# A hybrid decoder layer on one core: expert queries, choosing and dots of the first tiles placed inside the mixer

## The chip, the core and the metric

The kernel runs on one core of a Trainium2 chip. The core has a matrix engine (TensorE, here PE), three engines for elementwise work (VectorE = DVE, ScalarE = ACT, GpSimd = POOL) and a sync engine (SP); each runs its own instructions in the order in which they stand, and they wait for each other by semaphores. Sixteen DMA engines move data for the queues of SP, ACT and POOL. The metric is the device time of one launch in microseconds (us).

## The reference

One layer over 1024 prompt tokens and 8 sampled sequences of 8 tokens, width 1024, all in float32. A mixer (sliding-window attention of 8 heads beside a gated delta rule of 8 heads) is followed by PEER, which takes 16 experts for each of 8 heads, 128 slots a token, out of 16384 single-neuron experts. A gated term and a last norm close it.

```python
def decoder_layer(h, ...):
    h = h + hybrid_mixer(rmsnorm(h, norm_mix), ...)      # in-projection, attention | delta rule, out-projection
    h = h + peer(rmsnorm(h, norm_ffn), ...)
    gate = sigmoid(rmsnorm(h, norm_ple) @ ple_gate)
    return h + (p_l @ ple_in) * gate

def block(xb):                                            # inside peer
    q = (xb @ wq).reshape(blk, PEER_HEADS, PEER_QDIM)
    s1 = jnp.einsum('thd,hnd->thn', q[..., :half], keys1)
    s2 = jnp.einsum('thd,hnd->thn', q[..., half:], keys2)
    v1, i1 = lax.top_k(s1, PEER_TOPK)
    v2, i2 = lax.top_k(s2, PEER_TOPK)
    cand = v1[..., :, None] + v2[..., None, :]            # 16 x 16 sums a head
    sc, ci = lax.top_k(cand, PEER_TOPK)
    expert = i1[ci // PEER_TOPK] * N_KEYS + i2[ci % PEER_TOPK]
    act = gelu(jnp.einsum('td,thkd->thk', xb, u_tab[expert]))
    return jnp.einsum('thk,thkd->td', softmax(sc) * act, v_tab[expert])
```

## The kernel before, in words

The tokens form nine tiles: tiles 0 to 7 of 128 prompt tokens, and tile 8, the 64 sampled tokens. `mixer_block` takes all nine through the mixer, writes the rows to HBM (`h_after_mixer`) and ends; `peer_block` then begins with fresh on-chip memory.

**Mixer.** `w_in` and `w_out` lie on chip whole, loaded by SP at the start (L179 to L196), while ACT's queue loads small constants (L695 to L708); ACT's first computation on a tile is the sum of squares of its rows, L718. A prompt tile is a chain that goes back and forth between engines: DVE starts at L968; score softmax; a block inverse in six levels, where PE makes a product (L561), DVE or ACT combines it, PE makes another pair (L573, L574) and DVE subtracts it (L1105). After the levels PE computes `heads` (L581) three times, with products of the next tile's queries (L385) put between; DVE waits for the third of them at L1116, then for ACT's squares at L1130. While a tile runs, the next one's projections fill PE's gaps ("ahead"). The sampled tile comes last, alone.

**Expert half.** A line of 176 steps of eight rows: parts u0 to u5, u6, v6, u7, v7, u8, v8 (the last two half as long). For a row of a part u, POOL gathers 128 rows of `peer_u` by an indirect DMA into a ring of six buffers (L1492) and DVE takes 128 dot products with the tokens (`dot`, L1935); for a part v it gathers from `peer_v` and DVE adds the weighted rows up (`accumulate`, L1943). Beside part u(i), the queries (PE, L1530), scores (L1541) and the choosing of 16 out of 128 and 16 out of 256 (DVE, L1844 to L1899, twelve pieces a tile) of tile i+1 are made. For tiles 0 to 5 the sum over `peer_v` is dense: ACT makes one-hot factors for 192 groups (L1711, L1714, L1717), PE multiplies them (L1556), ACT stores the group (L1726), eight of them go to HBM at a time, and PE then multiplies the whole of `peer_v` by them in two passes of 128 blocks (L1569), three tiles a pass. A table (`V_STEPS`) says how many blocks a step takes. Nine gates (`GATES`, one a tile, some 40 matmuls and two norms each) start at the steps of `BEGIN`; one of them lies behind the line.

## Time and profile before

| | |
|---|---|
| device time, median of 3 runs | 4586.28 us (4582.92 to 4589.3) |
| the profiled execution | 4582.22 us, of which the span is 4580.5 us |
| mixer, to the last addition of the sampled tile | 0 to 1414 us |
| expert half | 1419 to 4580.5 us |
| PE busy / DVE busy / ACT busy / POOL busy | 3318.6 / 2918.2 / 1526.9 / 1822.0 us |
| granted TensorE clock, mean | 0.835 |
| DMA | 1041 MB, mean 227 GB/s |

Busy time is the time in which an engine executed something; matmuls overlap and their ends are modelled. A releaser ("<-") is what ended a wait. Records of one line that stand together in time are shown as one row with their count.

### The profile page before, as it was taken

How to read it: one execution, taken by the hardware profiler on the slowest of the kernel's cores; microseconds unless marked ns; L12 is line 12 of the kernel's file. 1: busy time of each engine (PE TensorE's matmuls, PEld its weight loads, DVE VectorE, ACT ScalarE, POOL GpSimd, SP SyncE). 2: the span in 40 equal slices, each digit the busy share in tenths (PEclk: the TensorE clock that was granted, in tenths of full speed). 3: DMA queues.
4: the chain of work that ended last, by engine and by line, in shares of the span. 5: the costliest groups of instructions: out<-in, count | busy, mean ns of one | idle time of the engine just before them, and what ended most of it. 6: DMA issues, size and time to landing. Idle time of an engine off the chain costs nothing.

```text
span 4580.5 us, 45717 instructions
## 1 busy us (share of the span) xinstructions
PE 3318.6 (72%) x15470; PEld 2600.0 (57%) x15470; DVE 2918.2 (64%) x6176; ACT 1526.9 (33%) x3710; POOL 1822.0 (40%) x1471
## 2 busy tenths in 40 slices
...
PEclk9999999999767655556555999999999899999967
...
GB/s 149 6 15 15 15 15 1 15 15 10 13 35 137 253 234 272 298 311 289 307 302 298 370 347 362 346 363 366 357 351 357 378 363 312 310 397 300 290 303 217
DMA packets 394145, 1041.26 MB, mean 227 GB/s; under 512 B 57367, under 2 KB 162359, under 8 KB 390826
## 3 DMA queue, kind: packets, MB, share of 16 engines
...
q1 hardware_dynamic: 179652, 249.53, 15.9%
...
q8 instruction: 134, 2.20, 0.2%
...
HBM read 977.06 MB, written 62.03 MB: 227 GB/s over the span
## 4 chain that ended last, share of the span: by engine, by line
PE 30%; DMA 17%; DVE 10%; POOL 6%; issue 2%; SPq 1%; ACT 1%; DVEq 1%; ACTq 0%; POOLq 0%
PE pbank L1569 23%; DMA expert_rows<-in_peer_u_dram,expert_all 8%; DMA v_blocks<-in_peer_v_dram 8%; POOL expert_rows L1492 6%; DVE expert_rows L1935 3%; PE pbank L1530 3%; PE pbank L1556 2%; PE pbank L1598 2%; DMA c_two<-h_after_mixer 1%; DVE wq_sb L1943 1%; DVE top_idx L1847 0%; DVE top_idx L1854 0%; SPq L1449 0%; DVE onehot L1888 0%; DVE onehot L1884 0%
## 5 line engine op out<-in xcount | busy, mean ns | idle before, releaser
L1492 POOL DMA_INDIRECT expert_rows<-in_peer_u_dram,expert_all x1088 | 1425.9, 1311 | 1004.0 <-DVE dots L1935 687.2
L1935 DVE CUSTOM_DVE_ANT_0 expert_rows<-expert_rows,c_two 128x1024 f32<-128x1024 f32 x1088 | 1295.8, 1224 | 397.3 <-DMA expert_rows<-in_peer_u_dram,expert_all 383.9
L1569 PE MATMUL pbank<-v_blocks,w_chunks 128*128 128x512 f32 x3072 | 1379.4, 606 | 104.2 <-DMA v_blocks<-in_peer_v_dram 101.2
L1569 PEld LDWEIGHTS pbank<-v_blocks,w_chunks 128*128 128x128 f32 x3072 | 940.3, 310 | 483.6 <-issue 148.6
L1556 PE MATMUL pbank<-slot_onehots 128*128 128x128 f32 x1536 | 285.5, 347 | 328.9 <-ACT slot_onehots L1717 274.9
L1492 POOL DMA_INDIRECT expert_rows<-in_peer_v_dram,expert_all x320 | 373.0, 1166 | 308.1 <-DVE wq_sb L1943 134.3
L347 POOL MEMSET w_in_sb<- 128x4096 f32 x1 | 3.5, 3511 | 1233.4 <-PE mbank L406 1233.4
L1556 PEld LDWEIGHTS pbank<-slot_onehots 128*128 128x128 f32 x1536 | 260.1, 252 | 376.4 <-issue 312.1
L1711 ACT ACTIVATE slot_onehots<-iota,slot_rows 128x128 f32<-128x128 f32 x1536 | 467.7, 390 | 7.3 <-ACT weight_stage L1726 7.3
L1530 PE MATMUL pbank<-cT_sb,wq_sb 128*128 128x128 f32 x2304 | 303.3, 299 | 14.9 <-ACT weight_stage L1726 7.9
L1530 PEld LDWEIGHTS pbank<-cT_sb,wq_sb 128*128 128x128 f32 x2304 | 300.4, 216 | 22.2 <-ACT cT_sb L1675 10.2
L1943 DVE SCALAR_TENSOR_TENSOR wq_sb<-expert_rows,weights,wq_sb 128x1024 f32<-128x1024 f32 x192 | 246.8, 1285 | 77.9 <-DMA expert_rows<-in_peer_v_dram,expert_all 71.0
L1717 ACT ACTIVATE slot_onehots<-slot_onehots,slot_rows 128x128 f32<-128x128 f32 x768 | 245.4, 390 | 13.5 <-issue 0.4
L1714 ACT ACTIVATE slot_onehots<-slot_onehots,p_one 128x1024 f32<-128x1024 f32 x192 | 220.6, 1149 | 13.5 <-issue 0.3
L1105 DVE TENSOR_TENSOR att_sc<-att_sc,mbank 128x512 f32<-128x512 f32 (+1 forms) x168 | 102.0, 668 | 152.6 <-PE mbank L574 152.6
L1943 DVE SCALAR_TENSOR_TENSOR h_six<-expert_rows,weights,h_six 128x1024 f32<-128x1024 f32 x128 | 164.4, 1284 | 41.0 <-DMA expert_rows<-in_peer_v_dram,expert_all 31.8
L1726 ACT ACTIVATE weight_stage<-pbank 128x512 f32<-128x512 f32 x192 | 111.5, 581 | 236.1 <-PE pbank L1556 161.8
L834 ACT ACTIVATE att_pT<-mbank 128x512 f32<-128x512 f32 (+1 forms) x84 | 44.8, 585 | 434.5 <-PE mbank L561 434.5
L376 PE MATMUL mbank<-aT_sb,w_in_sb 128*128 128x128 f32 x1536 | 182.1, 277 | 1.5 <-DVE aT_sb L920 1.5
L376 PEld LDWEIGHTS mbank<-aT_sb,w_in_sb 128*128 128x128 f32 x1536 | 178.1, 194 | 1.8 <-issue 1.8
L1547 PE MATMUL pbank<-p_ident,weights 128*128 128x128 f32 x6 | 2.5, 419 | 202.8 <-DVE weights L1927 202.8
L1751 ACT ACTIVATE cT_sb<-pbank,g_ple_sb 128x128 f32<-128x128 f32 (+1 forms) x72 | 19.1, 376 | 383.7 <-PE pbank L1582 383.7
(367 smaller groups left out, 4221.6 us busy)
## 6 DMA issues: line engine op xcount, KB each, us to landing
v_blocks<-in_peer_v_dram SPq DMA_DIRECT2D x256, 512.0 KB, 7.6
...
```

The costliest lines, as they stand in the source:

```text
L376: m = t.matmul(bank[6 + b % 2][:, c * P:c * P + r], w_in[:, k, w:w + P], aT[:, k, 0:r], start=(k == 0), stop=(k == KD - 1))
L1105: m = v.tensor_tensor(xv, xv, zv, ALU.subtract)
L1492: g.indirect_dma_start(rows[:, n % RING, :], None, u_tab if kind == "u" else v_tab, bass.IndirectOffsetOnAxis(ap=idx[:, at:at + 1], axis=0 ...
L1530: m = t.matmul(dst[:, r * P:(r + 1) * P], wq[:, k, n * P:(n + 1) * P], cT[:, k, :], start=(k == 0), stop=(k == KD - 1))
L1556: m = t.matmul(dst[:, q * P:(q + 1) * P], ab[:, n % 2, 1, q, :], ab[:, n % 2, 0, q, :], start=True, stop=True)
L1569: m = t.matmul(bank[2 * i + b][:, :], wc[:, k % 2, i * P:(i + 1) * P, r], vb[:, n % 4, b * 512:(b + 1) * 512], start=(e == 0), stop=(e == ...
L1711: ac.activation(both[:, f, q, :], iota[:, :], ACT.Abs, bias=eT[:, 1 + f, 4 * n + q:4 * n + q + 1])
L1714: ac.activation(flat, flat, ACT.Relu, scale=-1.0, bias=one[:, :])
L1717: m = ac.activation(both[:, 0, q, :], both[:, 0, q, :], ACT.Copy, scale=eT[:, 0, 4 * n + q:4 * n + q + 1])
L1726: ac.activation(stage[:, :, at:at + 4, :].rearrange("p k q r -> p q k r"), src[:, :].rearrange("p (q k r) -> p q k r", q=4, r=EB), ACT.Cop ...
L1935: v.tensor_tensor_reduce(out=rows[:, n % RING, :], in0=rows[:, n % RING, :], in1=c[:, i % 2, :], scale=1.0, scalar=0.0, op0=ALU.mult, op1= ...
L1943: v.scalar_tensor_tensor(h, rows[:, n % RING, :], wgt[:, k:k + 1], h, ALU.mult, ALU.add).then_inc(used[n % RING], 1)
```

## The change

`mixer_block` and `peer_block` become one function, `layer`, with a `mixer_half` and an `expert_half` that share buffers. What it does:

- **Order of the tiles.** The sampled tile is tile 0 and goes first, alone; the prompt tiles are 1 to 8. The loops over tiles are unrolled.
- **Weights of the mixer.** They are no longer kept on chip. At the start ACT's queue copies `w_in`, `w_out` and the query weights `peer_wq` from HBM to HBM in the layout that is needed (`relaid`, 23 pieces of 1 MB, 45 DMAs, behind the constants). SP streams the pieces through a ring of four (`ws`), 15 for a prompt tile, and 8 more where a tile also makes expert queries. SP issues a piece when the piece four places before it was used, in the order of `W_FIRST`, between its other loads and stores.
- **Expert work in the mixer.** Tiles 1, 2, 3, 4 and 6 make the queries and scores of the expert tiles 0 to 4 (`ASK`) on PE, between `heads` and after them. DVE has 16 points in a tile, in front of waits, where `feed` puts a share of the tile's pieces of choosing (`CHOOSE`) and of its dots (`DOTS_IN`, 448 in all: u0, half as long, and u1 to u3). The shares go by the numbers in `POINTS`. POOL gathers for them.
- **Expert half.** The line has 120 steps: u4 to u8, v7, v8, v0. The dense tiles are 1 to 6; the 192 groups are spread over steps 0 to 71 (8 in 3 steps; before 2 a step), pass 1 over 41 steps (before 47), pass 2 over 40 (before 46). Four gates start behind the line (before: one).

```diff
-    V_STEPS = [[(4, j) for j in range(1, 16)] + [(5, j) for j in range(16)] + [(6, j) for j in range(16)],
-               [(V6, j) for j in range(2, 16)] + [(U7, j) for j in range(16)] + [(V7, j) for j in range(16)]]
-    GATES = (0, 1, 2, 6, 7, 3, 4, 5, 8)
+WRING = 4
+ASK = {1: 0, 2: 1, 3: 2, 4: 3, 6: 4}
+PARTS = [("u", i) for i in range(ALLT)] + [("v", 7), ("v", 8), ("v", 0)]
+DENSE = range(1, 7)
+W_STEPS = (0, 72)
+V_STEPS = ((38, 79), (80, N_LINE))
+GATES = (1, 2, 3, 7, 8, 4, 5, 6, 0)
+BEGIN = (80, 85, 90, 98, 114, TAIL, TAIL + 4, TAIL + 8, TAIL + 12)
+POINTS = {"a": 10, "d": 3, "f": 4.5, "t1": 2.6, "z1": 3.8, "t2": 2.5, "z2": 7.7, "t3": 2.9, "z3": 4.1, "t4": 2.9,
+          "z4": 2.9, "t5": 2.0, "z5": 2.9, "y": 1.1, "k": 10.3, "l": 3.6}
+CHOOSE = {2: 0, 3: 1, 4: 2, 5: 3, 7: 4}
+DOTS_IN = {2: 16, 3: 56, 4: 56, 5: 56, 6: 96, 7: 70, 8: 98}
...
+                def feed(e, point):
+                    u, choose, rows_now = FEED.get((e, point), (None, (), ()))
+                    for n in choose:
+                        dve_best(dve, u, n // 3, n % 3)
...
+                    for n in rows_now:
+                        part = max(q for q in range(EARLY) if FIRST[q] <= n)
+                        dve_dot(dve, part, n - FIRST[part])
...
+                        feed(i, "y")
+                        dve.wait_ge(s["yz_ps"], i)
...
+                        if n >= WRING:
+                            piece_done(*W_FIRST[n - WRING])
...
+                        sp.dma_start(dst, src).then_inc(ws_in[n % WRING], 16)
```

In the rows below a row is a line, the operation, what it writes and reads, the shape and a count. First PE, from the end of the last level of a prompt tile to the delta rule's output (before: tiles 1 to 6, a loop; after: tile 3, a tile that asks). L581 and L1046 are `heads`, L385 and L825 the next tile's queries, L359 transposes of the normed expert tokens, L907 expert queries, L367 expert scores. Before:

```order
L581 MATMUL mbank6<-cs_sb,att_sc 128x64 x8
L385 MATMUL mbank2<-aT_sb,w_in_sb 128x128 x8
L592 REGISTER_ALU
L581 MATMUL mbank7<-cs_sb,att_pT 128x64 x8
L385 MATMUL mbank2<-aT_sb,w_in_sb 128x128 x8
L581 MATMUL mbank6<-cs_sb,att_sc 128x64 x8
L385 MATMUL mbank2<-aT_sb,w_in_sb 128x128 x16
L609 MATMUL mbank0<-dn_s2,dn_rT 128x128
L612 MATMUL mbank0<-dn_rows 128x64 x2
```

After:

```order
L359 MATMUL mbank5<-ident,c_three 128x128 x4
L1046 MATMUL mbank6<-cs_sb,att_sc 128x64 x8
L825 MATMUL mbank2<-aT_sb,w_ring 128x128 x8
L907 MATMUL mbank4<-cT_sb,w_ring 128x128 x32
L1046 MATMUL mbank7<-cs_sb,att_pT 128x64 x8
L825 MATMUL mbank2<-aT_sb,w_ring 128x128 x8
L907 MATMUL mbank5<-cT_sb,w_ring 128x128 x32
L1046 MATMUL mbank6<-cs_sb,att_sc 128x64 x8
L825 MATMUL mbank2<-aT_sb,w_ring 128x128 x16
L367 MATMUL mbank4<-keysT_sb,pqT_sb 128x128 x4
L907 MATMUL mbank5<-cT_sb,w_ring 128x128 x32
L1084 MATMUL mbank0<-dn_s2,dn_rT 128x128
```

Three blocks of expert queries (32 matmul rows each), the transposes and a block of scores now stand in front of the output's first product; two of those blocks stand in front of the third `heads`, for which DVE waits.

Then DVE at the same place. L1116 and L1660 wait for the third `heads`; L1130 and L1675 wait for ACT; the feed point "y" lies in front of the first, "k" in front of the second. L381 is a dot (two rows each), L430 to L450 are a piece of choosing. Before:

```order
L938 SCALAR_TENSOR_TENSOR cacc_sb<-cin_sb,conv_w_sb,cacc_sb 128x128 x8
L1116 TENSOR_TENSOR dn_rows<-cs_sb,mbank6 128x512
L1117 TENSOR_TENSOR dn_vb<-dn_s2,dn_eg 128x512
L936 TENSOR_SCALAR cacc_sb<-cin_sb,conv_w_sb 128x128 x4
L938 SCALAR_TENSOR_TENSOR cacc_sb<-cin_sb,conv_w_sb,cacc_sb 128x128 x4
L1130 TENSOR_REDUCE m_rn<-cs_sb 128x8
L1135 TENSOR_TENSOR dn_s2<-mbank1,m_pair_diag 128x128 x4
```

After, tile 3:

```order
L381 ISA expert_rows,slot_data<-expert_rows,c_three 128x1024
L381 ISA slot_data 128x1
L1660 TENSOR_TENSOR dn_rows<-cs_sb,mbank6 128x512
L1661 TENSOR_TENSOR dn_vb<-dn_s2,dn_eg 128x512
L1471 TENSOR_SCALAR cacc_sb<-cin_sb,conv_w_sb 128x128 x4
L1473 SCALAR_TENSOR_TENSOR cacc_sb<-cin_sb,conv_w_sb,cacc_sb 128x128 x4
L430 TENSOR_SCALAR best_ab<-best_idx 128x32
...
L450 SCALAR_TENSOR_TENSOR slot_data<-expert_keys 128x32
L381 ISA expert_rows,slot_data<-expert_rows,c_three 128x1024
L381 ISA slot_data 128x1
...
L1675 TENSOR_REDUCE m_rn<-cs_sb 128x8
```

One dot stands in front of the wait for `heads` now; the last piece of a choosing and nine dots stand in front of the wait for ACT.

Last, ACT at the start of the program, from its constants to the first tile's sum of squares (L718 before, L1231 after). Before:

```order
L704 DMA conv_w_sb<-in_conv_w_dram 128x12x1 x4
L708 DMA sink_s<-in_attn_sinks_dram 8x1 x8
L712 ACT_TABLE_LOAD
L712 ACTIVATE neg_a_sb<-neg_a_sb 128x8
L714 ACTIVATE neg_a_sb<-neg_a_sb 128x8
L718 ACTIVATE aT_sb,m_stats<-x_and_h 128x1024
```

After:

```order
L1190 DMA sink_s<-in_attn_sinks_dram 8x1 x8
L1205 DMA relaid_weights<-in_w_in_dram 128x4x64 x16
L1212 DMA relaid_weights<-in_w_out_dram 128x4x256
...
L1214 DMA relaid_weights<-in_w_in_dram 1024x1x256 x6
L1215 DMA relaid_weights<-in_w_in_dram 1024x1x256
L1217 DMA relaid_weights<-in_w_in_dram 1024x1x256 x2
L1219 DMA relaid_weights<-in_peer_wq_dram 1024x1x256 x8
L1222 ACTIVATE neg_a_sb<-neg_a_sb 128x8
L1224 ACTIVATE neg_a_sb<-neg_a_sb 128x8
L1231 ACTIVATE aT_sb,m_stats<-x_and_h 64x1024
```

The 45 copies from HBM to HBM stand between the constants and ACT's first computation, in its one order.

## Rows read from the trace of the kernel before

**Rows 1.** Page part 2, the span in 40 slices: granted TensorE clock in tenths.

```profile
PEclk9999999999767655556555999999999899999967
```

**Rows 2.** Stretches: length; PE, PEld, DVE, ACT, POOL busy (records); clock; DMA share; GB/s.

```profile
496.00:633.00 137.00, 122.73 (x860) 107.64 (x859) 68.73 (x156) 34.55 (x72) 0.00 (x0) 0.94 0.04 13
...
1187.00:1419.00 232.00, 143.85 (x847) 100.12 (x846) 77.24 (x238) 29.92 (x79) 7.32 (x6) 0.70 0.11 28
...
2009.00:2263.00 254.00, 104.47 (x555) 95.85 (x555) 210.34 (x493) 180.34 (x468) 166.44 (x129) 0.58 0.84 299
...
2550.00:3426.00 876.00, 854.27 (x3103) 654.36 (x3102) 617.72 (x1451) 530.92 (x1365) 477.35 (x369) 0.99 0.97 357
...
3448.00:4331.00 883.00, 788.08 (x1951) 532.37 (x1952) 558.59 (x779) 50.32 (x98) 459.11 (x384) 0.95 0.91 342
```

**Rows 3.** Waits of DVE in one prompt tile, 524 to 661 us: total, times, longest.

```profile
DVE att_sc L1105 <- PE mbank L574: 17.6, 5, 7.7
...
DVE att_pT L1071 <- PE mbank L561: 13.7, 5, 2.9
...
DVE dn_rows L1116 <- PE mbank L581: 10.3, 1, 10.3
...
DVE gate_small L975 <- ACT gate_small L788: 9.9, 1, 9.9
...
DVE m_rn L1130 <- ACT cs_sb L847: 3.6, 1, 3.6
```

**Rows 4.** DVE line L968, the first of a tile, 490 to 640 us: durations, first and last start.

```profile
L968 DVE TENSOR_TENSOR gate_small<-ab_raw_sb,dtb_sb x2: 166/166/167, 496.0 to 632.7; 128x8 f32<-128x8 f32 x2
```

**Rows 5.** PE in order of time: start, duration, what; a tile's end, then expert queries.

```profile
608.54 3.73 PE L385 MATMUL mbank<-aT_sb,w_in_sb 128*128 128x128 f32 x16
...
614.05 2.00 PE L385 MATMUL mbank<-aT_sb,w_in_sb 128*128 128x128 f32 x16
...
2699.76 6.64 PE L1530 MATMUL pbank<-cT_sb,wq_sb 128*128 128x128 f32 x58
```

**Rows 6.** ACT in order of time, 2100 to 2112 us: the ends of two groups.

```profile
2105.24 0.57 ACT L1726 ACTIVATE weight_stage<-pbank 128x512 f32<-128x512 f32 x1
...
2110.63 0.57 ACT L1726 ACTIVATE weight_stage<-pbank 128x512 f32<-128x512 f32 x1
```

**Rows 7.** DVE groups by line, part u2, 2009 to 2263 us.

```profile
L1935 DVE CUSTOM_DVE_ANT_0 expert_rows<-expert_rows,c_two 128x1024 f32<-128x1024 f32 x128 | 151.1, 1221 | 37.4 <-DMA expert_rows<-in_peer_u_dram,expert_all 35.6
```

**Rows 8.** Starts of the dots or accumulations of one part: u2, u5, v7.

```profile
L1935 DVE CUSTOM_DVE_ANT_0 expert_rows<-expert_rows,c_two x128: 1217/1220/1227, 2009.0 to 2261.9; 128x1024 f32<-128x1024 f32 x128
...
L1935 DVE CUSTOM_DVE_ANT_0 expert_rows<-expert_rows,c_two x127: 1217/1224/1299, 2796.3 to 3103.5; 128x1024 f32<-128x1024 f32 x127
...
L1943 DVE SCALAR_TENSOR_TENSOR wq_sb<-expert_rows,weights,wq_sb x128: 1278/1285/1331, 4014.8 to 4288.1; 128x1024 f32<-128x1024 f32 x128
```

**Rows 9.** Startup in order of time: ACT's queue and engine, then SP's queue.

```profile
4.86 26.17 ACTq L704 DMA_DIRECT2D conv_w_sb<-in_conv_w_dram  x4
...
39.16 1.28 ACT L712 ACT_TABLE_LOAD   x1 [39.16 <-DMA sink_s<-in_attn_sinks_dram]
...
86.58 0.39 ACT L751 ACTIVATE kv_sb<-mbank 128x256 f32<-128x256 f32 x1
...
6.61 29.91 SPq L188 DMA_DIRECT2D w_in_sb<-in_w_in_dram  x8
...
36.55 1.01 SPq L190 DMA_DIRECT2D w_in_sb<-in_w_in_dram  x1
```

**Rows 10.** Sampled tile: ACT's first, then DVE's residual additions, 1180 to 1420 us.

```profile
1200.38 1.06 ACT L718 ACTIVATE aT_sb<-x_and_h 64x1024 f32<-64x1024 f32 x1 [9.17 <-DMA x_and_h<-in_x_sample_dram]
...
L961 DVE TENSOR_TENSOR x_and_h<-dn_rT,mbank x4: 680/684/689, 1180.6 to 1413.6; 128x512 f32<-128x512 f32 x2, 64x512 f32<-64x512 f32 x2
```

**Rows 11.** Last gate in order of time: its first and last ACT instruction.

```profile
4544.42 1.06 ACT L1741 ACTIVATE p_junk<-wq_sb 64x1024 f32<-64x1024 f32 x1
...
4575.36 0.29 ACT L1772 ACTIVATE gate_stats<-gate_stats,p_eps 64x1 f32<-64x1 f32 x1
```

More of the change, by code:

```diff
@@ L40 @@
 SLOTS = PH * TOPK
+HALF = SLOTS // 2
 PLE = 256
+PB = PLE // P
 EPS = 1e-6
@@ new lines, with n_slots @@
+W_FIRST, _done = weight_order()
+W_NO = {w: n for n, w in enumerate(W_FIRST)}
+W_USED = {}
+for _w in _done:
+    if not (_w[0] == "pq" and _w[1] % 2):
+        W_USED[_w] = len(W_USED) + 1
+RING = 6
+STEP = 8
+EARLY = 4
+PARTS = [("u", i) for i in range(ALLT)] + [("v", 7), ("v", 8), ("v", 0)]
+DENSE = range(1, 7)
+GROUP, PIECE, EB = 3, 32, 4
+NPIECE = P // PIECE
+CHUNKS = NK // EB
+def n_slots(p):
+    return SLOTS if PARTS[p][1] else HALF
+FIRST = [sum(n_slots(q) for q in range(p)) for p in range(len(PARTS) + 1)]
@@ new lines, with share, groups_at, v_blocks_at @@
+W_GROUPS = 32 * len(DENSE)
+W_STEPS = (0, 72)
+V_STEPS = ((38, 79), (80, N_LINE))
+def share(n, steps, t):
+    lo, hi = steps
+    if not lo <= t < hi:
+        return range(0)
+    t -= lo
+    return range(t * n // (hi - lo), (t + 1) * n // (hi - lo))
+def groups_at(t):
+    return share(W_GROUPS, W_STEPS, t)
+def v_blocks_at(t):
+    for g, steps in enumerate(V_STEPS):
+        r = share(NK, steps, t)
+        if len(r):
+            return range(g * NK + r.start, g * NK + r.stop)
+    return range(0)
@@ L52, in mixer_block, with layer @@
+FEED = feed_table()
+def layer(nc, sems, a, out, h_rows, spill, relaid):
     with ExitStack() as ctx:
@@ L1359, in peer_block @@
[L1359 to L1366 removed]
+        gs = sb("gate_sum", [P, 2, 5 * PH])
```

3643 lines of the change are left out of this document (1899 added, 1744 removed).

## The prediction

> **What bounds the kernel now.** I first read the clock over the span [rows 1] and then the stretches [rows 2], which show three different limits. In a prompt tile of the mixer PE is busy 122.7 of 137 us at a clock of 0.94, and DVE 68.7. In part u2 of the expert half DVE is busy 210 of 254 us and PE 104, at 0.58. In the two passes over `peer_v` PE is busy 854 of 876 us and 788 of 883, with the DMA engines at 0.97 and 0.91. So the idea has a real object: PE rests where DVE works, and the reverse. A tile begins every 136.7 us [rows 4] and DVE waits about 68 us in it (137 - 68.7), of which the five waits shown make 55 [rows 3]. Those waits are answers of a chain (DVE, PE, DVE, ...), and work put into one is free only while it is shorter than that wait. The expert half, 1419 to 4580 us, is long because DVE's dots stand in one line: 15.9 us a step in u2, 19.4 in u5, 17.1 in v7 [rows 8].
>
> **Startup.** ACT reaches its first computation at 39.2 us now, behind its constants, and the first tile's `kv_sb` comes 46 us after that, at 86.6 [rows 9]. In the changed kernel 45 copies stand between. They hold some 29,700 runs: 17 x 1024 and 4,096 of 1 KB, and 8,192 of 256 bytes. SP's nearest rows bound what they cost an issuing queue: 1.01 us for 1024 runs of 1 KB when the queues were free, and 29.9 us for 8 x 1024 runs of 256 bytes behind other loads, 3.7 us per 1024 [rows 9]. That gives 30 to 110 us. I take 79, in the upper half: the 23 MB have to move meanwhile, at 290 GB/s (between the 299 of u2 and less for small runs) 79 us. ACT is free at 118 then.
>
> The Trainium skill, "DMA: Bandwidth & Descriptors", section "Issuing engines are not separate DMA queues", speaks against this step: transfers started from different engines run on the same 16 DMA engines, so copies on ACT's queue take the bandwidth that SP's first loads need. By that rule, and if each byte counted once as read and once as written, the 23 MB would hold ACT to about 39 + 132 = 171 us, 53 more than I take. The two passes agree as far as they go: with three queues at work and the DMA engines at 0.97 and 0.91 they move 357 and 342 GB/s in all [rows 2].
>
> The sampled tile took 213 us from ACT's first instruction (1200.4) to its last addition (1413.6), alone on the chip [rows 10]; it has no other work beside it after either. So 118 + 213 = 331. Then the row's store, the next rows' load and the keys' load stand on SP before the next tile's front, which I put at 25 us as an estimate from the 9.2 us that ACT waited for the sampled rows [rows 10]; and 46 us of front, as above. Tile 1 starts at **402 us**; before, the first prompt tile started at 87 and the sampled tile took 232 us at the end [rows 2]. The order alone is worth nothing, the copies cost some 80.
>
> **The prompt tiles.** Costs of the fed work, by u2: a dot is 151.1/128 = 1.18 us [rows 7], and choosing with the little beside it 210.3 - 151.1 = 59 us a tile [rows 2, 7]. A tile with a choosing and 56 dots gives DVE 125 us more, beside 68.7 of its own: twice its waits. Such a tile becomes bound by DVE, at no less than 194 us instead of 137, and the question is what stays idle.
>
> The largest leftover is at the third `heads`. DVE waits 10.3 us there now [rows 3]. In the tiles that ask, PE has two blocks of expert queries and the transposes ahead of it; 58 matmul records of such a block took 6.64 us, so 64 take 7.3 [rows 5], and the added delay is about 16 us. Yet point "y" has the weight 1.1 of 66.8, one dot and no more; the weight 10.3 stands at "k", whose wait was 3.6 us [rows 3]. At "k" the feed of 19 us covers the third query block. So 10.3 + 16 - 2 = 24 us stay idle at "y". A PE that has waited starts low: the same query block of the next tile took 3.73 us right after a wait and 2.00 us next time [rows 5]; I add 8 us for that. The fourth query block and the scores lie behind "k" and "l" and cost nothing.
>
> Beside this, 13 us of short waits (68 - 55), and 10 us for weight pieces and gathers that come late: 37 us of waiting for 128 dots in u2 [rows 7] is 16 for 56, and part of it is hidden. At the start point "a" the feed is 19 us where the wait was 9.9; it stands in front of the gates' formula, so PE's next products wait for it, but DVE is the bound there.
>
> Sums: tiles 3 and 4, 68.7 + 125 + 24 + 8 + 13 + 10 = 249. Tile 2 (choosing, 16 dots) 202. Tile 1 (nothing fed; PE's 4 x 7.3 + 5 of transposes and scores in its chain) 136.7 + 34 + 10 = 181. Tile 5 (no query, leftover at "y" 10.3 - 2 = 8) 68.7 + 125 + 8 + 23 = 225. Tile 6 (96 dots, no choosing) 68.7 + 113 + 32 + 23 = 237. Tile 7 (choosing, 70 dots) 68.7 + 142 + 8 + 23 = 242. Tile 8 (98 dots; some 54 of its own, since no next tile is prepared) 201. Together **1786 us**; with 15 us for the last stores and the halves' seam the expert half starts at 402 + 1786 + 15 = **2203**, before 1419. SP's order matters little inside a tile: it waits for pieces used, and the rows' store and load stand behind those.
>
> **The expert half.** Removed: 56 of 176 steps. In the first 38 steps ACT makes 2.67 groups a step; a group takes 5.39 us from end to end [rows 6], so 14.4 a step and nearly as much as DVE's 15.9. With the stores and queries between I take 17.5 a step, between 15.9 and 19.4 [rows 8]: **665 us**. Pass 1: the same 128 blocks and nearly as many groups beside them, 41 steps of gathers for 47. Bounds: 876 us as now, and 806 if the DMA engines set it (357 GB/s x 876 us is 313 MB, less 6 steps of 8 gathers of 0.52 MB, 25 MB) [rows 2]; I take **830**. Pass 2: 883 as now, or by the same count 302 - 25 = 277 MB at 342 GB/s, 810 [rows 2]; three gates fewer lie in it, so **815**. The start and the turn between the passes stay, 15 + 21. The tail: one gate took 31 us from ACT's first to its last instruction [rows 11]; four now start behind the line, each where the one before ends: 4.2 + 4 x 31.2 + 5 = **134**, before 43. Sum: 15 + 665 + 830 + 21 + 815 + 134 = 2480 us, before 3161. The gain is 681, not the 56 x 16 = 900 that the steps suggest, since the passes and the groups don't shrink with the line.
>
> **Total.** 2203 + 2480 = 4683, and the 1.7 us by which the profiled execution's 4582.2 exceeds its span: 4685. That execution lies 4 us under the median of 4586.3, within the spread of the runs, so I say **4685 us**, 2.1% slower. Its own range, by the bounds above (startup -49 to +53, first steps -60 to +70, passes -29 to +114, tail -75), is 4580 to 4800.
>
> **Rivals.**
>
> *The mixer absorbs the work (faster).* If PE's queries run on while DVE is at "k" and the earlier points of the next tile, if gathers and pieces are never late and copies hide, then the leftovers go: 32 us in four tiles, 10 in eight, 20 in tile 1, 30 at the start, 30 in the first steps: 4685 - 288 = 4397; with half of that 4541. I use 4500. For it: DVE's 68 us of waits are there in each tile. Against it: "y" gets one dot, in the order of both engines. It ends below 4577 once over 108 us of my leftovers don't come. Chance 0.20.
>
> *PE falls to its low level in the longer tiles (slower still).* Where PE was busy 62% of a stretch its clock was 0.70, and 0.58 where 41% [rows 2]; a long tile has 157 us of PE work in 249, 63%. A query block would take twice as long and so would the level products: some 25 us more in six tiles, 4835. Against it: the longer answers fall into waits that the feeds fill anyway. Chance 0.17. The Trainium skill, "TensorE: Matmul & The Clock Gate", section "HAM oscillation", describes just this, short bursts of matmuls between waits that keep the clock from staying up; the stretches agree.
>
> *The ring of four starves PE.* A tile that asks needs 23 pieces, 13 of them in a fifth of the tile, beside the gathers. With 30 us more in five tiles, 4835. Chance 0.10.
>
> *The expert half doesn't shrink*: the denser groups and blocks push the first 79 steps to u5's 19.4 or more, and pass 2 to 883: 4685 + 120 = 4805. Chance 0.08. My own case keeps 0.45.
>
> **Range and chances.** 4500 to 4870 leaves out the better half of the first rival and the worst of the next two. A difference of 0.2% is about what a measurement of this kernel can tell. Faster: 0.20, and 0.03 of my own case. Within 0.2%: 0.03. Slower: 0.74.
>
> **What would show it.** After: ACT's first sum of squares near 118 us; the first prompt tile near 402; tiles 3 and 4 over 240 us apart, with DVE's longest wait at the subtraction behind the third `heads`, over 20 us; expert half from about 2200; the last 130 us in gates. If tiles 3 and 4 are near 200, the first rival holds. If PE's clock in tiles 3 to 6 is under 0.8, or the matmuls behind `piece_in` wait for DMA, the next two. I am wrong as a whole if the expert half takes under 2400 us.

## The result: 4724 us, 3.1% slower, and the profile after

The changed kernel takes 4724.3 us (median of 4 runs, 4723.2 to 4731.0) against 4584.6 us of the kernel before on the same chip; the ratio is 1.0314 with a 95% interval of 1.0287 to 1.0341. 4685 was predicted, with 4500 to 4870 as the range. The profiled execution has a span of 4729.3 us.

The terms of the sum, each read from the trace after (a tile's start is the start of its first DVE row, L1503; the end of tile 8 its last residual addition, L1496):

| term | predicted us | measured us |
|---|---|---|
| ACT's first sum of squares | 118 | 106.1 |
| sampled tile's last addition | 331 | 317.6 |
| tile 1 starts | 402 | 388.3 |
| tiles 1 to 4 | 181, 202, 249, 249 | 169.0, 215.0, 232.9, 233.1 |
| tiles 5 to 8 | 225, 237, 242, 201 | 213.9, 248.7, 230.6, 227.4 |
| expert half, first dot | 2203 | 2177.4 |
| first dot to first block of pass 1 | 680 | 707.2 |
| pass 1, turn, pass 2 | 830, 21, 815 | 853.3, 8.6, 851.7 |
| end of pass 2 to the end | 134 | 131.1 |

So the part to the first dot grew by 758 us (1419 before), and the rest shrank by 610 (3161 to 2552). The stretches of the trace after, in the columns of [rows 2]: tiles 2, 3, 6 and 8, then the expert half up to pass 1, pass 1, pass 2 and the tail.

```profile
557.30:772.30 215.00, 170.94 (x1220) 163.41 (x1220) 145.95 (x422) 44.09 (x88) 27.97 (x22) 0.88 0.48 181
772.30:1005.20 232.90, 170.90 (x1204) 163.60 (x1203) 191.18 (x502) 41.53 (x85) 75.60 (x56) 0.83 0.65 235
1452.20:1700.90 248.70, 172.66 (x1204) 164.95 (x1203) 182.09 (x349) 41.17 (x85) 130.87 (x96) 0.80 0.82 309
1931.50:2158.90 227.40, 124.49 (x656) 113.20 (x654) 169.81 (x299) 29.29 (x61) 126.06 (x92) 0.72 0.70 247
2177.40:2884.60 707.20, 311.99 (x1644) 285.49 (x1645) 526.58 (x1231) 569.33 (x1487) 419.51 (x321) 0.58 0.82 293
2884.60:3737.90 853.30, 809.43 (x2632) 598.13 (x2630) 477.14 (x1002) 497.90 (x1288) 385.70 (x320) 0.98 0.92 342
3746.50:4598.20 851.70, 781.68 (x1787) 516.64 (x1787) 436.01 (x352) 52.55 (x106) 351.94 (x314) 0.96 0.81 304
4598.20:4729.30 131.10, 86.44 (x205) 37.07 (x204) 22.61 (x30) 41.47 (x86) 0.00 (x0) 0.83 0.05 17
```

Where [rows 2] show a tile with DVE at 68.7 of 137 us, tile 3 has it at 191 of 233. PE does 171 us of work there for 123, at a clock of 0.83 for 0.94. In the first stretch of the expert half ACT is the busiest engine, 569 of 707; in u2 before it was DVE [rows 2].

The end of tile 3, DVE and then PE in order of time. The first DVE row is the one dot at point "y", the second the subtraction behind the third `heads`.

```profile
945.68 1.23 DVE L381 CUSTOM_DVE_ANT_0 expert_rows<-expert_rows,c_three 128x1024 f32<-128x1024 f32 x1
...
968.75 0.69 DVE L1660 TENSOR_TENSOR dn_rows<-cs_sb,mbank 128x512 f32<-128x512 f32 x1 [21.84 <-PE mbank L1046]
```

```profile
946.89 7.93 PE L907 MATMUL mbank<-cT_sb,w_ring 128*128 128x128 f32 x64
...
958.23 3.74 PE L907 MATMUL mbank<-cT_sb,w_ring 128*128 128x128 f32 x32
963.15 3.84 PE L907 MATMUL mbank<-cT_sb,w_ring 128*128 128x128 f32 x32 [1.18 <-DMA w_ring<-relaid_weights]
966.82 1.90 PE L1046 MATMUL mbank<-cs_sb,att_sc 128*128 128x64 f32 x16
...
973.07 7.31 PE L907 MATMUL mbank<-cT_sb,w_ring 128*128 128x128 f32 x64
...
984.69 7.31 PE L907 MATMUL mbank<-cT_sb,w_ring 128*128 128x128 f32 x64
```

DVE stands 21.8 us on PE, which computes two blocks of expert queries meanwhile; the two that follow lie behind. This is the wait that the prediction put at 32 us (24 + 8) in tiles 2, 3, 4 and 6; it is 32.1, 21.8, 21.3 and 25.7 us there, and 26.8 in tile 1.

### The profile page after: what moved, and what is told of

Read it like the earlier page. It is cut to its first block, busy times and chain, and to the rows that moved or that the text cites. A ratio compares the mean times of both kernels' runs of the same rounds, so it can differ in the third digit from the quotient of the medians.

```text
span 4729.3 us, 46438 instructions
## 1 busy us (share of the span) xinstructions
PE 3395.6 (72%) x15950; PEld 2753.0 (58%) x15950; DVE 2903.1 (61%) x6163; ACT 1511.2 (32%) x3691; POOL 1795.9 (38%) x1466
## 4 chain that ended last, share of the span: by engine, by line
PE 29%; DMA 13%; ACT 10%; DVE 1%; ACTq 1%; SPq 1%; issue 1%; DVEq 0%
PE pbank L1943 21%; DMA v_blocks<-in_peer_v_dram 11%; ACT slot_onehots L2050 4%; PE pbank L1970 3%; PE pbank L1914 2%; ACT slot_onehots L2053 2%; ACT slot_onehots L2056 2%; DMA spread_weights<-weight_stage 2%; PE pbank L1930 2%; ACT weight_stage L2064 1%; PE pbank L1976 1%; ACTq L2051 1%; SPq L1823 0%; DMA c_three<-h_after_mixer 0%; ACT cT_sb L2089 0%
## 5 line engine op out<-in xcount | busy, mean ns | idle before, releaser
L319 POOL DMA_INDIRECT expert_rows<-in_peer_u_dram,slot_data x1088 | 1416.1, 1302 | 2214.6 <-DVE slot_data L381 1258.1
L381 DVE CUSTOM_DVE_ANT_0 expert_rows<-expert_rows,c_three 128x1024 f32<-128x1024 f32 x1088 | 1295.6, 1225 | 364.8 <-DMA expert_rows<-in_peer_u_dram,slot_data 349.5
L1943 PE MATMUL pbank<-v_blocks,w_chunks 128*128 128x512 f32 x3072 | 1390.5, 610 | 114.6 <-DMA v_blocks<-in_peer_v_dram 105.9
L319 POOL DMA_INDIRECT expert_rows<-in_peer_v_dram,slot_data x320 | 357.6, 1117 | 554.2 <-DVE wq_sb L2197 507.1
L2197 DVE SCALAR_TENSOR_TENSOR wq_sb<-expert_rows,slot_data,wq_sb 128x1024 f32<-128x1024 f32 x320 | 411.5, 1286 | 161.5 <-DMA expert_rows<-in_peer_v_dram,slot_data 155.4
L1026 PE MATMUL mbank<-att_sc,att_pT 128*128 128x128 f32 (+1 forms) x672 | 137.3, 389 | 236.6 <-DVE att_sc L1648 213.1
L2053 ACT ACTIVATE slot_onehots<-slot_onehots,one 128x1024 f32<-128x1024 f32 x192 | 220.5, 1148 | 13.5 <-issue 0.4
L815 PE MATMUL mbank<-aT_sb,w_ring 128*128 128x128 f32 x1536 | 196.1, 290 | 1.4 <-DVE aT_sb L1455 1.4
L815 PEld LDWEIGHTS mbank<-aT_sb,w_ring 128*128 128x128 f32 x1536 | 193.8, 208 | 1.8 <-DVE aT_sb L1455 1.8
L907 PE MATMUL mbank<-cT_sb,w_ring 128*128 128x128 f32 x1280 | 150.4, 278 | 9.0 <-DMA w_ring<-relaid_weights 9.0
L907 PEld LDWEIGHTS mbank<-cT_sb,w_ring 128*128 128x128 f32 x1280 | 148.0, 195 | 10.0 <-DMA w_ring<-relaid_weights 10.0
```

The lines of the kernel that those rows point to most:

```text
L319: nc.gpsimd.indirect_dma_start(rows[:, n % RING, :], None, u_tab if kind == "u" else v_tab, bass.IndirectOffsetOnAxis(ap=idx[:, at:at + 1] ...
L381: nc.vector.tensor_tensor_reduce(out=rows[:, n % RING, :], in0=rows[:, n % RING, :], in1=c[:, i % 3, :], scale=1.0, scalar=0.0, op0=ALU.mu ...
L815: m = t.matmul(bank[6 + b % 2][:, c * P:(c + 1) * P], w[:, k, (n % 2) * P:(n % 2 + 1) * P], aT[:, k, :], start=(k == 0), stop=(k == KD - 1))
L907: m = t.matmul(dst[:, r * P:(r + 1) * P], w[:, k, (r % 2) * P:(r % 2 + 1) * P], cT[:, k, :], start=(k == 0), stop=(k == KD - 1))
L1026: m = t.matmul(bank[hh // 4][0:r, (hh % 4) * P:(hh % 4) * P + r], bt[0:r, hh, 0:r], rhs, start=True, stop=True)
L1943: m = t_.matmul(bank[2 * i + b][:, :], wc[:, k % 2, i * P:(i + 1) * P, r], vb[:, n % 4, b * 512:(b + 1) * 512], start=(e == 0), stop=(e == ...
```

## The experiments

Twelve kernels were run. Each ratio is to the kernel before on the same chip, whose medians there lie between 4583.0 and 4588.3 us; the difference named is to the 4724.3 us of the changed kernel.

Several runs leave a part of the changed kernel as it is, and so show how much such a part varies. Five executions have the same mixer (the changed kernel's and those of the denser steps, the shorter tail, the thin dots in the line and tile 5's rows first): tiles 1 to 8 take 1751.5 to 1770.6 us together, tile 2 207 to 215, tile 6 245 to 251, and each other tile varies by under 6 us. The changed kernel's own execution, 4731.0 us, is the longest of its four and has the longest mixer of the five. The stretch up to pass 1 takes 705 to 714 us in six executions that do not change it, and pass 2 852 to 865 in six.

### Where the fed tiles lose their time

**The feed weights one place earlier.**

```diff
-          "z4": 2.9, "t5": 2.0, "z5": 2.9, "y": 1.1, "k": 10.3, "l": 3.6}
+          "z4": 2.9, "t5": 2.0, "z5": 2.9, "y": 10.3, "k": 3.6, "l": 1.1}
```

> Three weights of the feed table are moved one place: y 10.3, k 3.6, l 1.1 in place of 1.1, 10.3, 3.6. Same work, same counts. Theory A (the prediction's: time is lost because point y gets one dot while DVE waits 22 to 32 us there for PE): that wait falls under 8 us in tiles 2, 3, 4 and 6, at k under 7 us come back, these tiles get about 15 us shorter and the others 3 to 5, in all -75 us, about 4650. Rival B (PE is the bound in this stretch: in tile 3 it runs from 938 to 1003 us with 3 us of gaps, while DVE has some 50 us of work there): the wait moves from y to k and to the next tile's first row; a tile gains under 5 us, in all -25 or less, 4700 or more.

Measured: 4705.8 us (4684.6 to 4707.3), ratio 1.0254 (1.0212 to 1.0297), so 18 us less. Tiles 3 and 4 are 232.4 and 232.6 us long, 0.5 less. Tile 6 is 12.8 us shorter, and 9 under the shortest of the five executions with the same mixer; tile 2 is 11.5 shorter, and 3 under their shortest; the other tiles lie within 2 us of that spread. DVE's waits in tiles 3 and 4 together, first of the changed kernel, then of this run:

```profile
DVE dn_rows L1660 <- PE mbank L1046: 43.1, 2, 21.8
DVE expert_rows L381 <- DMA expert_rows<-in_peer_u_dram,slot_data: 14.1, 8, 3.8
```

```profile
DVE dn_rows L1660 <- PE mbank L1046: 18.7, 2, 11.7
DVE m_rn L1675 <- ACT cs_sb L1376: 16.0, 2, 8.0
DVE gate_small L1503 <- ACT kv_sb L1268: 15.0, 2, 7.5
```

The wait behind `heads` falls from 43.1 to 18.7 us for the two tiles, and 16.0 and 15.0 us stand at the next two places where DVE needs PE or ACT. So rival B's numbers came in tiles 3 and 4: from the transposes behind the last level to the next tile PE has no gap over 2.1 us in the changed kernel, and DVE's order inside this stretch does not shorten it. In this run PE has one longer gap there, 5.2 us for a weight piece, which it now reaches before the piece has landed; PE's waits for pieces are 21.8 us in the whole run, 9.0 in the changed kernel. In tile 6, which chooses nothing, the shift helps.

**Thin expert queries.**

```diff
-                        for k in range(KD):
+                        for k in range(1):
```

> The expert queries inside the mixer take one of the eight partial products (8 matmuls a block in place of 32 pairs over eight slices), so that 28 of each block's 32 matmuls and 6.4 us of its 7.3 are left out; the rest of the program is as it was. Theory A: only the two blocks ahead of the third heads count, 13 us in each of tiles 2, 3, 4 and 6, and all four in tile 1 (25 us), in all about -77 us, 4647. Rival B (PE's stretch from the last level to the next tile is the bound): all four blocks count until DVE's 50 us bind, about 20 us in four tiles and 25 in tile 1, in all about -105 us, 4620. If PE's low clock were what costs (third theory), less PE work makes the clock of tiles 2 to 6 lower still and the gain stays under 40 us.

Measured in one run: 4688.9 us, 35 less. Against the shortest of the five executions with the same mixer, tile 1 is 15 us shorter and tile 6 is 5.5; tiles 2 to 4 are within 2 us. Tile 3 of this run, and DVE's waits in tiles 3 and 4 together:

```profile
749.40:979.10 229.70, 152.51 (x980) 144.55 (x979) 191.41 (x502) 41.25 (x85) 74.28 (x56) 0.77 0.67 244
```

```profile
DVE dn_rows L1660 <- PE mbank L1046: 29.2, 2, 14.7
DVE expert_rows L381 <- DMA expert_rows<-in_peer_u_dram,slot_data: 21.4, 11, 4.7
```

Neither A's sum nor B's came, but the third theory's, a gain under 40 us at a still lower clock: with 26 us of query products left out, tiles 3 and 4 are as long as before. Two things stand against the gain. The clock falls to 0.77, and the wait behind `heads` stays at up to 14.7 us, of which 4.4 are PE's own wait for a weight piece; and DVE's waits for gathered rows rise to 21.4 us in tiles 3 and 4, where the five executions have 10 to 14. How much is the clock's and how much the rows' this run does not tell.

**Thin dots in the mixer.**

```diff
+            cols = slice(0, 64 if p < EARLY else D)
-            nc.vector.tensor_tensor_reduce(out=rows[:, n % RING, :], in0=rows[:, n % RING, :], in1=c[:, i % 3, :], scale=1.0,
+            nc.vector.tensor_tensor_reduce(out=rows[:, n % RING, cols], in0=rows[:, n % RING, cols], in1=c[:, i % 3, cols], scale=1.0,
```

> The 448 dots inside the mixer run over 64 of their 1024 columns, so that about 1.07 us of each is left out; gathers and choosing stay. If DVE is the bound of the fed tiles as the prediction has it: tiles 3 and 4 about -55 each, tile 2 -12, tile 5 -60, tile 6 -80, tile 7 -70, tile 8 -70, in all about -400 us, 4320. Rival C (late gathers set the pace where many dots stand, tiles 6 and 8 with 34 and 26 us of waits for rows): these two gain under 45 each and the sum is -330 or less. The expert half is the same either way, about 2550 us.

Measured in one run: 4565.7 us, 159 less, where 400 or 330 were expected. Tiles 3 to 8 lose 29, 28, 32, 22, 38 and 27 us. Tile 6 has 96 dots; its stretch and DVE's wait for rows in it, here, and the same wait and the gathers of the same tile in the changed kernel:

```profile
1362.00:1588.70 226.70, 161.98 (x1204) 154.57 (x1203) 87.64 (x349) 41.22 (x85) 95.39 (x96) 0.88 0.88 339
```

```profile
DVE expert_rows L382 <- DMA expert_rows<-in_peer_u_dram,slot_data: 98.5, 49, 5.9
```

```profile
DVE expert_rows L381 <- DMA expert_rows<-in_peer_u_dram,slot_data: 33.7, 19, 4.8
...
L319 POOL DMA_INDIRECT expert_rows<-in_peer_u_dram,slot_data x96 | 130.9, 1363 | 117.9 <-DVE slot_data L381 94.7 <-issue 23.2
```

DVE's work fell from 182 to 88 us and its waits for rows rose from 33.7 to 98.5. A fed dot has two prices that lie over each other: some 1.2 us of DVE and a gather (1.36 us on POOL, and its way through a ring of six). Where nine dots stand together, six rows can be there and the others come at the gathers' pace: at "k" in tile 3 of the thin queries six of nine dots follow each other and the last three wait 3.7, 2.5 and 2.5 us for their rows. Cheaper dots alone therefore give back 0.35 to 0.4 us each (157 to 177 us of the mixer for 448). A deeper ring was not run.

### The start

**Pieces straight from the weights.**

```diff
-                        if i_n == 0 and kind_n in first_cols:
+                        if kind_n == "pq":
+                            src, dst = wpq[:, :, k_n * 256:(k_n + 1) * 256], ws[:, n % WRING, :, :]
+                        elif kind_n in first_cols:
...
-                for k in range(8):
-                    act.dma_start(relay("pq", k), wpq[:, :, k * 256:(k + 1) * 256]).then_inc(s["relay_all"], 16)
```

> 17 of the 45 copies from HBM to HBM (dn, kv, z and pq pieces, 17 MB) are left away; SP loads those pieces straight from the weights in runs of 1 KB, as the changed kernel does for its first tile. Theory: the copies only hold ACT at the start; ACT's first sum of squares moves from 106 to about 52 us, and the time by as much, -50 us, about 4675, with pieces that land in 8.3 us for 7.1 and no more than 2 us of added waits a tile. Rival: runs of 1 KB hold the stream back; PE's waits for pieces grow from 9 us in all to over 40 and the gain is under 15 us.

Measured: 4662.6 us (4656.7 to 4675.7), ratio 1.0170 (1.0135 to 1.0205), 62 less. ACT's queue at the start of the changed kernel, and ACT's first sum of squares in both:

```profile
28.67 11.36 ACTq L1205 DMA_DIRECT2D relaid_weights<-in_w_in_dram  x16
...
50.12 17.64 ACTq L1214 DMA_DIRECT2D relaid_weights<-in_w_in_dram  x6
...
78.47 25.81 ACTq L1219 DMA_DIRECT2D relaid_weights<-in_peer_wq_dram  x8
...
106.06 1.04 ACT L1231 ACTIVATE aT_sb<-x_and_h 64x1024 f32<-64x1024 f32 x1
```

```profile
51.03 1.04 ACT L1225 ACTIVATE aT_sb<-x_and_h 64x1024 f32<-64x1024 f32 x1
```

ACT starts 55.0 us earlier and so does the first tile (114.6 for 169.8). PE's waits for pieces are 10.1 us in the whole run, 9.0 before the edit, and a piece of 1 KB runs lands in 7.7 or 8.2 us for 7.1: the theory holds, and these 17 copies bought nothing here. The last 7 us lie within the runs' spread.

### The expert half

**Denser first steps.**

```diff
-W_STEPS = (0, 72)
-V_STEPS = ((38, 79), (80, N_LINE))
-ADD_AT = {79: 0, TAIL: 1}
+W_STEPS = (0, 60)
+V_STEPS = ((32, 76), (77, N_LINE))
+ADD_AT = {76: 0, TAIL: 1}
```

> The 192 groups stand in steps 0 to 59 of the line (before: 0 to 71), pass 1 in steps 32 to 75, pass 2 in 77 to 119. Theory (the first steps wait for ACT's groups, 5.4 us each, and the passes for PE): the first block of pass 1 starts some 600 to 620 us into the expert half in place of 707, since 96 groups are ready then; the passes hold three steps of gathers more each and get 10 to 30 us longer. Together -40 to -70 us, about 4670. Rival D (the DMA engines set the passes, at 346 GB/s and 0.93): each pass takes the 12.6 MB more as 37 us, and the sum is -20 or less. Rival E (dots set the first steps, 15.9 us a step): 32 steps take no less than 32/38 of 707, 595, but the rest of the line gets the whole difference back, 0.

Measured: 4833.1 us (4830.7 to 4845.5), ratio 1.0538 (1.0513 to 1.0564), 109 *more*. The stretch up to pass 1, and pass 1:

```profile
2173.70:2881.10 707.40, 291.46 (x1508) 264.56 (x1509) 439.88 (x1017) 572.31 (x1496) 346.12 (x267) 0.57 0.70 252
2881.10:3835.30 954.20, 842.47 (x2768) 619.05 (x2767) 534.94 (x1168) 488.16 (x1277) 436.14 (x350) 0.94 0.87 323
```

The first block comes after 707.4 us, where it came after 707.2: 32 steps with 102 groups take as long as 38 with 101. So ACT's groups set this stretch, as the theory had it, but at 7.0 us a group with everything between, not 5.4, and pulling them into fewer steps gains nothing. Pass 1 then needs 954 us for 853, which none of the three expectations foresaw. PE's work on the blocks of `peer_v` alone (12 matmuls a block; PE and PEld), up to ACT's last group in the pass and behind it, in the changed kernel and then here:

```profile
2884.60:3594.50 709.90, 575.48 (x1262) 382.56 (x1263) 0.98 0.95 356
3594.50:3737.90 143.40, 124.03 (x275) 84.30 (x274) 0.94 0.75 276
```

```profile
2881.10:3510.90 629.80, 442.41 (x962) 291.48 (x963) 0.96 0.89 329
3510.90:3835.30 324.40, 263.79 (x575) 176.91 (x574) 0.89 0.84 313
```

The groups end 80 us sooner, and by then 80 of the 128 blocks are done, where it was 105. The 48 that are left take 324 us, where 23 took 143: 181 us more, and with the 80 that is the whole 101. The table spreads the blocks evenly over the steps of the pass; when the groups end in fewer of these steps, more blocks stand behind them and run alone.

**A shorter tail.**

```diff
-BEGIN = (80, 85, 90, 98, 114, TAIL, TAIL + 4, TAIL + 8, TAIL + 12)
+BEGIN = (80, 85, 90, 98, 114, TAIL, TAIL + 3, TAIL + 6, TAIL + 9)
```

> The four gates behind the line start three stages after each other in place of four, so that the first products of one can run beside the last norm of the one before. Prediction's theory: each of the four is a chain of 31 us that starts where the one before ends, so the stretch from the last block of pass 2 to the end, 131 us, loses 3 x 6 to 3 x 9 us: about 108, and the time 4702. Rival: PE's 20 us of products a gate and the wait for the sum's buffers keep the chain as it is; under 8 us.

Measured: 4729.3 us (4719.4 to 4741.9), ratio 1.0315 (1.0291 to 1.0339): no gain. PE at the seam of the first and second of these gates, in the changed kernel and in this run:

```profile
4623.20 3.60 PE L1976 MATMUL pbank<-wq_sb,key_scores_left 128*128 128x512 f32 x8
4635.39 1.94 PE L1956 MATMUL pbank<-ident,wq_sb 128*128 128x128 f32 x8 [8.59 <-DVE wq_sb L2219]
4637.71 0.69 PE L1961 MATMUL pbank<-ident,key_scores_left 128*128 128x128 f32 x2 [0.38 <-ACT cT_sb L2089]
```

```profile
4612.62 3.60 PE L1976 MATMUL pbank<-wq_sb,key_scores_left 128*128 128x512 f32 x8
4620.70 1.94 PE L1956 MATMUL pbank<-ident,wq_sb 128*128 128x128 f32 x8 [4.48 <-DVE wq_sb L2219]
4625.62 0.69 PE L1961 MATMUL pbank<-ident,key_scores_left 128*128 128x128 f32 x2 [2.98 <-ACT cT_sb L2089]
```

The first transposes come 4 us sooner, and the next step waits 3 us more for ACT, which now has the last norm of the gate before in front of it. The gates start 30.7 us apart before the edit and some 30 after, and the tail is 129.9 us long for 131.0. The rival's number holds, but not its reason: it is ACT, not PE's products or the buffers, that holds the next gate back.

**Thin dots in the line.** The opposite of the thin dots above:

```diff
+            cols = slice(0, D if p < EARLY else 64)
```

> The 640 dots that stay in the line of the expert half run over 64 of their 1024 columns, so that about 1.07 us of each is left out, 685 us of DVE's time; the gathers, the choosing and the dots in the mixer are as they were. Theory: in the changed kernel the dots no longer set the expert half (ACT's groups set its first 38 steps, PE's blocks the passes), so it loses under 60 us of 2552 and the time is above 4665. Rival: DVE's line still sets its pace: -250 us or more, under 4475.

Measured in one run: 4740.5 us, no gain, though 685 us of DVE's work are gone.

```profile
2161.00:2870.00 709.00, 309.45 (x1642) 282.95 (x1643) 218.26 (x1264) 568.67 (x1486) 315.07 (x333) 0.58 0.80 300
2870.00:3734.00 864.00, 814.03 (x2635) 599.78 (x2633) 154.91 (x968) 498.24 (x1289) 289.47 (x308) 0.97 0.88 332
```

DVE is busy 218 of 709 us and 155 of 864 and the stretches are as long as they were. The dots do not set the expert half of the changed kernel any more. Nor do the gathers, which this run leaves as they were: with part u3 back in the line (below) the first stretch holds 23 gathers more and is 29 us shorter. ACT's groups set the first stretch, with what ACT waits for in it (in the changed kernel 51 us for PE's query products, 35 for the rows of tile 5 and 21 for its stores, of 138 idle); in the passes PE is the busiest engine, and most of its idle time (40 of 44 us in pass 1, 66 of 70 in pass 2 of the changed kernel) is waits for blocks to land. That is where the gain of the removed steps went: 192 groups and 256 blocks stayed, and the steps that covered them are gone.

**The rows of tile 5 first.** The changed kernel's ACT and SP at the seam of the halves:

```profile
2172.29 0.51 ACT L2033 ACTIVATE slot_data<-slot_data 128x384 f32<-128x384 f32 x1
2207.91 1.06 ACT L329 ACTIVATE cT_sb<-c_three 128x1024 f32<-128x1024 f32 x1 [35.12 <-DMA c_three<-h_after_mixer]
```

```profile
2168.79 23.60 SPq L1823 DMA_DIRECT2D wq_sb<-in_peer_wq_dram  x4
2192.43 5.76 SPq L325 DMA_DIRECT2D c_three<-h_after_mixer  x2
```

```diff
             def _(sp):
+                c_load(sp, 5)
                 for b in range(4):
```

> One load is moved: at the start of the expert half SP issues the rows of tile 5 (0.5 MB) ahead of the four 2 MB loads of the query weights, not behind them. In the changed kernel ACT stands idle there for 35 us (2173 to 2208 us) on these rows, with its groups queued behind. Theory (ACT's groups set the stretch until pass 1): ACT starts some 30 us earlier, the first block of pass 1 comes 25 to 32 us earlier and the end as well, about 4695. Rival (another engine sets the stretch, the line of dots or the stores): the idle time comes back as waits before the first block, under 10 us.

Measured: 4715.0 us (4706.5 to 4721.4), ratio 1.0294 (1.0274 to 1.0313), 9 less. ACT does begin at once:

```profile
2153.92 1.04 ACT L329 ACTIVATE cT_sb<-c_three 128x1024 f32<-128x1024 f32 x1
```

The first block comes after 688.4 us, 17 to 26 sooner than in the six executions that leave this stretch alone. So more than half of the 35 us are won in the stretch that ACT sets. Pass 2 takes 867.6 us, 16 more than in the changed kernel but 3 over the longest of its unchanged executions, so whether anything is lost there again is not shown; of the medians' 9 us this run does not tell how much is the edit's and how much spread.

### Together, and part of the move undone

**Four edits at once** (weights of the feed, pieces, denser steps, shorter tail).

> Four edits together: the feed weights one place earlier (alone -18 us), pieces loaded straight from the weights (alone -62), the denser first steps and the shorter tail of the two runs before this one. If they stand in different stretches and add up: -18 - 55 - 50 - 22 = -145 us, 4579, level with the kernel before. If the DMA engines are what the first two give way to, under -100, 4625.

Measured: 4760.1 us (4757.9 to 4767.4), ratio 1.0378 (1.0358 to 1.0399). The expectation was written before the denser steps were seen to cost 109 us; -18 - 62 + 109 + 0 is 29 more, and 36 were measured. The edits add up within the runs' spread.

**Three that gained** (weights of the feed, pieces, rows of tile 5 first).

> Feed weights one place earlier, pieces straight from the weights, and the rows of tile 5 first. They stand in three stretches (tiles, start, start of the expert half), so they should add: -18 - 58 - 28 = about -105 us, 4620. If the combination before this one lost something of the first two (its tiles 3 and 4 were 5 us longer), 4630.

Measured: 4642.8 us (4624.4 to 4653.5), ratio 1.0124 (1.0091 to 1.0158), 81 less; alone they gave 18 + 62 + 9 = 89. The sum hides a loss. PE's waits for pieces of the query weights in the whole run:

```profile
PE mbank L908 <- DMA w_ring<-in_peer_wq_dram: 44.8, 5, 11.9
```

In the changed kernel PE's waits for pieces were 9.0 us, with the direct pieces alone 10.1, with the moved feed weights alone 21.8. Together they delay each tile that asks, and tiles 3 and 4 are 7 and 9 us longer than in the changed kernel: what the rival of the direct pieces expected, over 40 us of waits, comes once PE reaches its queries sooner. A deeper ring, or copies of the query pieces alone, was not run.

**Part u3 back in the line.** As the run before, and:

```diff
-EARLY = 4
+EARLY = 3
-DOTS_IN = {2: 16, 3: 56, 4: 56, 5: 56, 6: 96, 7: 70, 8: 98}
+DOTS_IN = {2: 16, 3: 56, 4: 56, 5: 56, 6: 56, 7: 30, 8: 50}
-W_STEPS = (0, 72)
-V_STEPS = ((38, 79), (80, N_LINE))
+W_STEPS = (0, 80)
+V_STEPS = ((42, 90), (91, N_LINE))
```

> As the run before, and the 128 dots of part u3 go back from the mixer into the line of the expert half (320 dots in the mixer, 136 steps; groups over steps 0 to 79, pass 1 in 42 to 89, pass 2 in 91 to 135, tables moved to match). Theory: a dot costs 0.4 to 0.7 us in the fed tiles 6 to 8 (rows come late) and nothing in a line that waits for ACT and PE; the mixer loses 60 to 90 us, the first block of pass 1 stays some 680 us into the expert half, and the passes, with more gathers, gain up to 30 each: together -20 to -60 against the run before, about 4580. Rival (the DMA engines set the passes): the 67 MB more in the expert half take 190 us at 350 GB/s, and the time rises by 50 or more.

Measured: **4512.5 us** (4494.2 to 4526.1), ratio 0.9845 (0.9809 to 0.9881): 1.6% faster than the kernel before and 130 us under the run before. Tiles 6 and 8 of the run before and of this one, and this one's stretch up to pass 1:

```profile
1402.60:1639.90 237.30, 167.16 (x1189) 160.61 (x1188) 182.04 (x349) 40.12 (x82) 125.77 (x96) 0.83 0.91 323
1868.70:2085.30 216.60, 124.57 (x657) 113.09 (x655) 169.53 (x299) 30.70 (x62) 122.76 (x92) 0.71 0.74 262
```

```profile
1393.60:1579.80 186.20, 159.37 (x1189) 152.59 (x1188) 134.24 (x268) 40.20 (x82) 77.20 (x56) 0.91 0.86 300
1755.90:1906.80 150.90, 111.04 (x657) 100.25 (x656) 111.72 (x203) 30.71 (x62) 59.69 (x44) 0.83 0.59 209
1925.10:2589.30 664.20, 280.98 (x1410) 255.42 (x1411) 513.78 (x1096) 553.00 (x1454) 427.62 (x344) 0.56 0.90 330
```

Tiles 6, 7 and 8 lose 51, 53 and 66 us for 40, 40 and 48 rows: 1.32 us a row, nearly all of it (152 of 170 us) DVE's own work, so these rows stood beyond what the waits of their tiles hold. The whole expert half grows by 44 us only: the stretch up to pass 1 takes 29 less than in the run before (664, with 42 steps for 38) and pass 1 60 more (908). Not all of this is the rows'. The part that came in front has no queries beside it, so the first stretch has eight blocks of expert queries where it had eleven, and pass 1 eight for five. The theory's direction held, its price for a row was too low by half or more. The rival, 190 us for the bytes, did not come.

**Part u2 back as well** (192 dots in the mixer, none in tiles 6 to 8).

```diff
-EARLY = 3
+EARLY = 2
-DOTS_IN = {2: 16, 3: 56, 4: 56, 5: 56, 6: 56, 7: 30, 8: 50}
+DOTS_IN = {2: 16, 3: 56, 4: 56, 5: 64, 6: 0, 7: 0, 8: 0}
```

> As the fastest run so far (4512.5 us, 320 dots in the mixer), and part u2 goes back into the line as well: 192 dots in the mixer, none in tiles 6 to 8, 152 steps, two groups a step, pass 1 in steps 50 to 100, pass 2 in 102 to 151. Theory (a row in the mixer costs a gather's 1.3 us only where it stands beyond the waits of its tile; a row in the line is free only while ACT's groups take longer than the line): tiles 6 to 8 were near their floor and give 15 us each at most, tile 5 loses 10; the line now sets the first stretch, 50 steps of 15.9 us, 795 in place of 664; the passes get some 20 longer each. Together about +145, 4655. Rival (a row in the mixer costs 1.3 us wherever it stands): 128 rows less give -166 us in the mixer, nothing is lost in the expert half, 4350 to 4400.

Measured: 4567.3 us (median of 10 runs, 4547.4 to 4588.0), ratio 0.9969 (0.9947 to 0.9992): 55 us over the run before, not 145. The mixer loses 27 us, where 35 were expected (45 in tiles 6 to 8, which came, less 10 in tile 5, which were 14). The 136 rows that leave tiles 6 to 8 give back 0.33 us each: they lay mostly within these tiles' waits, and the rival's 1.3 us a row did not come. The first stretch:

```profile
1895.00:2608.10 713.10, 254.65 (x1197) 227.09 (x1195) 558.61 (x1059) 552.07 (x1455) 471.75 (x409) 0.54 0.95 354
```

It takes 713 us for 664, with the DMA engines at 0.95 and 354 GB/s, and the passes and the tail after it 29 us more, in which PE waits 128.1 us for blocks of v, 102.0 in the run before. Of the three splits that were run, 192, 320 and 448 rows in the mixer, 320 is the fastest; the tables of groups, queries and passes moved with the rows, and no value between was run.

## Why the prediction was right, point by point

- **The mixer.** The sum of its tiles was 1786 us for a measured 1771, and part of that is luck: each tile is off by 11 to 26 us, tiles 1, 3, 4, 5 and 7 too long and 2, 6 and 8 too short, and these errors cancel. Its largest leftover, the wait at "y", came in the tiles that ask, at 21 to 32 us for 32. The reason given with it was only half right. That "y" gets one dot is not what makes tiles 3 and 4 long: with nine times the weight there they were 0.5 us shorter. Nor is it the four query blocks alone: with an eighth of their products left the two tiles lost 3.3 us. With DVE busy 191 us of 233 and PE 171, what was taken from the one came back as waits for the other, for pieces or for rows; a single bound of these tiles is not shown.
- **DVE as the bound of a fed tile.** Right for the size (DVE was busy 191 and 182 us in tiles 3 and 6, and 194 and 182 were expected) and too simple: a row has DVE's price and a gather's. The 10 us that the sum had for late pieces and gathers was the term that was mis-sized: DVE waited 34 us for rows in tile 6 and 26 in tile 8, 24 and 16 more than the term, and these tiles came out 12 and 26 us over their sums.
- **The start.** 118 us for 106. The copies held ACT for 75.7 us (28.7 to 104.4), and 79 were expected; most of the rest is that ACT's constants were issued by 28.7, where the sum had 39.2 for them. Leaving out 17 of the 45 copies gave their time back one for one. The Trainium skill, "DMA: Bandwidth & Descriptors", section "Issuing engines are not separate DMA queues", states that copies on ACT's queue run on the same 16 DMA engines as SP's loads. The 171 us that the prediction estimated by that rule, with each byte counted twice, did not come.
- **The expert half.** 2480 us for 2552. The 15 us for its start was the weakest term: ACT stood 35 us there on a load queued behind 8 MB of others, a queue that the prediction did not read, and with that load first 17 to 26 of the 27 us too many in this stretch went. The passes were 23 and 37 us over; both were taken towards the lower bound, which goes by the DMA engines' bytes, while PE was busy 809 of 853 us at 0.98 and 782 of 852 at 0.96. The tail was right, and so was its reason: a chain of 31 us a gate. (The 43 us named for the tail before are 49 in the trace, 4331.7 to 4580.5; no sum uses them.) The total is closer than its parts: 26 us too long up to the first dot, 72 too short behind it.
- **The rivals.** The mixer did not absorb the work. The low clock was there (0.72 to 0.85 in tiles 3 to 8; its sign, under 0.8 in tiles 3 to 6, came in tiles 5 and 6 by a little, at 0.79 and 0.795); its rival's 25 us more in six tiles did not come, and how much of the 12 and 26 us in tiles 6 and 8 is the clock's no run separates. What the Trainium skill describes under "TensorE: Matmul & The Clock Gate", section "HAM oscillation", short bursts of matmuls between waits that keep the clock from staying up, fits the thin queries, where less PE work in tile 3 went with a clock of 0.77 for 0.83. The ring of four pieces cost 9 us in the whole run. The expert half did shrink.
